# Two hybrid transformer layers on eight cores: attention in wide steps with its preparation in units, one-block-ahead convolution, router steps inside the output projection, loads reordered

## The diff under test

In attention a step takes 1024 queries (two score matmuls, one `exp` of 128x1024, two value matmuls), the score banks are two pairs, and the finished value banks are copied to SBUF (`oe`) before the reciprocal, which is done in pieces of 128 columns, one small operation per step. The preparation of the next head is cut into units spread evenly over the steps; k is squared on VectorE, `rk` gets its Ln and Exp once per head. Head 0 is prepared inside `out_proj(mixcf)`. The convolution matmuls of block k+1 are issued before the normalisation of block k. The sum-of-squares matmul of a norm follows one square behind. x is read after the modulation and `w_in` loads are issued, into four buffers that share no memory with theirs. The attention output weights are loaded at the start of attention, and `cast()` follows them. `moe_layer()` becomes a generator: its constants are made during the last head, 24 of its 32 transposing steps between the groups of the last output projection; the expert weight buffers are filled in another order.

```diff
         def stat(dc):
-            P.act(sq[:, dc % 2, 0:n], src[:, dc, t0s:t0s + n], AF.Square)
-            P.mm(ps[:, bk, 0:n], ones(), sq[:, dc % 2, 0:n], dc == 0, dc == 7)
+            if dc < 8:
+                P.act(sq[:, dc % 2, 0:n], src[:, dc, t0s:t0s + n], AF.Square)
+            if dc >= 1:
+                P.mm(ps[:, bk, 0:n], ones(), sq[:, (dc - 1) % 2, 0:n], dc == 1, dc == 8)
...
             w_in_next[0] = w_in_load(0)
+            xin = [P.alloc("xin", [128, D], F32) for _ in range(4)]
...
-        cast()
         cstreams = [(ypx, SEQ, 0, XBLK)] + ([] if last else [(ypc, CTX, SEQ, [(0, 256)])])
...
+        for k in range(len(cjobs)):
+            yp, goff, b0, n = cjobs[k]
+            conv_a(yp, b0, n, k)
+            if k >= 1:
+                conv_b(cjobs[k - 1][1], cjobs[k - 1][2], cjobs[k - 1][3], k - 1)
+            ada_rest()
...
+                def ka(bk, T=T, g0=g0, n=n):
                     for kc in range(2):
+                        P.mm(ps[0:64, bk, 0:n], wkn[:, kc, h, :], ckvn[:, kc, g0:g0 + n], kc == 0, kc == 1)
+                    kv = kf[hp][0:64, g0:g0 + n]
+                    P.copy(kv, ps[0:64, bk, 0:n])
+                    P.tt(T["sk"][:, 0:n], kv, kv, ALU.mult)
...
+                if hasq:
+                    un += [(qa, None), (qb, None), (ka, None), (va_, None), (qc, qd), (kb, None)]
...
             def tick(s_):
+                s_.k += 1
+                while s_.un and (s_.n - len(s_.un)) * s_.slots < s_.n * s_.k:
+                    s_.unit()
+                    return
...
+        p0 = Prep(0, 1)
+        out_proj(mixcf, w_out, None, 6, p0.unit)
+        P.release(mixcf, w_out)
+        w_outa = P.alloc("w_outa", [128, 4, D], BF16)
+        wload([w_outa[:, :, :]], [w_out_d[l, 0:512, :].rearrange("(k p) c -> p k c", p=128)], "w_outa")
+        cast()
...
-            qblocks = [(b0, n, list(range(18))) for (b0, n) in XBLK] + ([] if last else [(SEQ, 256, [16, 17])])
+            qblocks = [(0, 1024, list(range(18))), (1024, 1024, list(range(18)))] + ([] if last else [(SEQ, 256, [16, 17])])
...
-        cstep = (len(its) - 70) // 18
-        cat = set(range(5, 5 + 18 * cstep, cstep))
+        cstep = (len(its) - 36) // 18
+        cat = set(range(3, 3 + 18 * cstep, cstep))
...
-                bs = 2 + (t % 3)
-                P.mm(ps[:, bs, 0:nq], kf[hp][:, j * 128:(j + 1) * 128], qf[hp][:, q0:q0 + nq], True, True)
-                P.act(pt[t % 4][:, 0:nq], ps[:, bs, 0:nq], AF.Exp, scale=rk[hp][:, j:j + 1])
-                if t % 4 == 3 and (h + 1) in pend:
-                    pend[h + 1].tick()
+                bs = 2 + 2 * (t % 2)
+                nb_ = max(1, nq // 512)
+                for i_ in range(nb_):
+                    w_ = min(512, nq)
+                    P.mm(ps[:, bs + i_, 0:w_], kf[hp][:, j * 128:(j + 1) * 128], qf[hp][:, q0 + i_ * 512:q0 + i_ * 512 + w_], True, True)
+                if nb_ == 2:
+                    P.act(pt[t % 3][:, :].w(lambda a: a.rearrange("p (b c) -> p b c", b=2)), ps[:, bs:bs + 2, :], AF.Exp, scale=rk[hp][:, j:j + 1])
...
+                        P.copy(o_[:, 0:w_], ps[:, i_, 0:w_])
+                        rc = rec[0]
+                        c0 = q0 + i_ * 512
+                        for p_ in range(0, w_, 128):
+                            small.append(lambda o_=o_, rc=rc, p_=p_, no=no, do=do:
+                                         P.recip(rc[no:no + 64, p_ % 256:p_ % 256 + 128], o_[do:do + 64, p_:p_ + 128]))
...
+            if small:
+                small.pop(0)()
...
+        if last:
+            cast(len(casts))
+            next(moe)
+            for b in range(4):
+                out_proj(mixa, w_outa, b, 3, (lambda: next(moe)) if b >= 1 else None)
...
-        load_h(0)
-        load_h(1)
+        mbc = P.alloc("mbc", [128, D], F32)
+        bcast(mbc, lambda dc: mod[:, 40 + dc, 0:1])
         prep_h(0)
```

More of the change, by code:

```diff
@@ L467, in vcol @@
         return vecs[0:rows, c0:c0 + n]
[L469 to L482, removed]
     P.act(sc2[:, :, 0], vecs[:, 0:8], AF.Silu)
@@ L515, in app @@
             P.act(hout[:, dc, ho:ho + n], tv, AF.Identity, bias=shv(dc, j))
-        st = [(lambda d=dc: stat(d)) for dc in range(8)] + [rs]
+        st = [(lambda d=dc: stat(d)) for dc in range(9)] + [rs]
         st += [(lambda d=dc: app(d)) for dc in range(8)]
@@ L587, in moe_layer, with bcast @@
         sbc = P.alloc("sbc", [128, D], F32)
[L588 to L592, removed]
+        def bcast(dst, colf):
+            dgs = [P.alloc("dgs", [128, 128], F32) for _ in range(2)]
             for half in range(2):
-                bk = 4 + n_ % 2
-                n_ += 1
                 for q in range(4):
@@ L598, in moe_layer @@
                     P.ts(dgs[q % 2][:, :], identf[:, :], colf(dc), ALU.mult)
-                    P.mm(ps[:, bk, q * 128:(q + 1) * 128], onesf, dgs[q % 2][:, :], True, True)
-                P.copy(dst[:, half * 512:(half + 1) * 512], ps[:, bk, :], eng="act")
-        wb = [P.alloc("wb", [128, 12288], BF16) for _ in range(2)]
+                    P.mm(ps[:, 6 + half, q * 128:(q + 1) * 128], onesf, dgs[q % 2][:, :], True, True)
+                P.copy(dst[:, half * 512:(half + 1) * 512], ps[:, 6 + half, :], eng="act")
+            P.release(*dgs)
+        bcast(gbc, lambda dc: gsf[:, dc, 0:1])
+        bcast(sbc, lambda dc: mod[:, 24 + dc, 0:1])
+        yield
+        P.release(rope)
+        wb = [P.alloc("wb", [128, 12288], BF16)]
         wch = [P.chan("wb%d" % c) for c in range(NCH)]
@@ L609, in preload @@
                 P.dma("sp", wb[c][:, 0:6144], V(wsl_d[0:128, :], "D_w", c, c + 1), P.chan("wp%d" % c))
-        for c in range(2):
-            preload(c)
-        hrow = P.alloc("hrow", [128, 16, HROW], BF16)
+        preload(0)
+        hrow = P.alloc("hrow", [128, 16, HROW], BF16, top=True)
         hrf = lambda c: V(hrow[:, :, 1024:1032].ap.bitcast(F32)[:, :, c:c + 1], "SB", hrow.base, hrow.base + hrow.nbytes)
         xrow = [P.alloc("xrow", [128, D], F32) for _ in range(3)]
-        xnr = P.alloc("xnr", [128, D], F32)
+        xnr = [P.alloc("xnr", [128, D], F32) for _ in range(2)]
@@ L617, in moe_layer @@
         lgT = [P.alloc("lgT", [8, 512], F32) for _ in range(2)]
-        junk = P.alloc("junk", [128, 512], BF16)
-        ssq = P.alloc("ssq", [128, 16, 2], F32)
-        rst = P.alloc("rst", [128, 16], F32)
+        junk = P.alloc("junk", [128, D], BF16)
+        ssq = P.alloc("ssq", [128, 16], F32, top=True)
+        rst = P.alloc("rst", [128, 16], F32, top=True)
         P.memset(hrow[:, :, 1024:HROW], 0.0, eng="pool")
         cox = [P.chan("o_x%d" % i_) for i_ in range(3)]
-        for b in range(4):
-            for dc in range(8):
-                P.mm(ps[0:8, 6, :], rwg[:, dc, :], xT[:, dc, b * 512:(b + 1) * 512], dc == 0, dc == 7)
-            lt = lgT[b % 2]
[L627 to L637, removed]
@@ new lines, in moe_layer, with finish, norm_out @@
+        tail = []
+        def finish():
+            while tail:
+                tail.pop(0)()
+        def norm_out(tt_, xr):
+            xn = xnr[tt_ % 2]
+            P.stt(xn[:, :], xr[:, :], rst[:, tt_:tt_ + 1], gbc[:, :], ALU.mult, ALU.mult)
+            P.tt(hrow[:, tt_, 0:1024], xn[:, :], sbc[:, :], ALU.add, eng="pool")
+        for st_ in range(32):
+            yield
+            b, q, half = st_ // 8, st_ % 8 // 2, st_ % 2
+            tt_ = b * 4 + q
+            lt = lgT[b % 2]
+            xr = xrow[tt_ % 3]
+            if q == 0 and half == 0:
+                for dc in range(8):
+                    P.mm(ps[0:8, 6, :], rwg[:, dc, :], xT[:, dc, b * 512:(b + 1) * 512], dc == 0, dc == 7)
+                P.copy(lt[:, :], ps[0:8, 6, :])
+            bk = 3 + st_ % 3
+            for q4 in range(4):
+                dc = half * 4 + q4
+                P.transpose(ps[:, bk, q4 * 128:(q4 + 1) * 128], xT[:, dc, tt_ * 128:(tt_ + 1) * 128], identf[:, :])
+            P.copy(xr[:, half * 512:(half + 1) * 512], ps[:, bk, :], eng="act")
+            if half == 1:
@@ L642, in moe_layer @@
                 P.act(rs, rs, AF.Exp, scale=-0.5)
[L643 to L648, removed]
+                tail.append(lambda tt_=tt_, xr=xr: norm_out(tt_, xr))
+            else:
+                finish()
@@ L649, in moe_layer @@
+        finish()
+        P.release(xT, gbc, sbc, *xrow, *xnr, junk, *lgT)
+        wb += [P.alloc("wb", [128, 12288], BF16) for _ in range(4)] + [P.alloc("wb", [128, 6144], BF16)]
+        for c in (1, 2):
             preload(c)
@@ L770, in moe_layer @@
         P.fence("D_hs", 0, NSLOT, csc)
+        load_h(0)
+        load_h(1)
+        for c in range(3, NCH):
+            preload(c)
         for c in range(NCH):
@@ L905, in build @@
             w_in_next[0] = w_in_load(0)
+            xin = [P.alloc("xin", [128, D], F32) for _ in range(4)]
+            cx = [P.chan("xin%d" % i_) for i_ in range(4)]
+            tiles = [(x_d, i, xT, i * 128) for i in range(16)] + [(ctx_d, i, cT, i * 128) for i in range(2)]
```

(135 more changed lines are left out.)

165 lines of the change are left out of this document (68 added, 97 removed).

## What the kernel has to compute

```python
for l in range(2):                      # both streams: x (2048 tokens), ctx (256), D = 1024
    h = rmsnorm(x) * (1 + scale) + shift            # shift, scale, gate = silu(c) @ ada_w + ada_b
    cols = h @ w_in[l]                              # 1440 columns: cq 384 | ckv 256 | kr 32 | conv 512 | fourier 256
    q = rope(rmsnorm(rmsnorm(cq) @ w_uq))           # 8 heads of 96
    k, v = from rmsnorm(ckv) @ w_ukv, shared rope key
    attn = softmax(q k^T / sqrt(96)) @ v            # 2304 keys: x and ctx
    conv = silu(layernorm(depthwise31(a * sigmoid(g))))
    four = real(fft2(cols_fourier))
    x = x + gate * (concat(attn, conv, four) @ w_out)
    h = rmsnorm(x) * (1 + scale2) + shift2
    x = x + gate2 * (swiglu(h) if l == 0 else top2_of_8_experts(h))
# ctx goes the same way in layer 0; in layer 1 it only gives keys and values
```

## Baseline

| | |
|---|---|
| time, three runs | 4246.35 us median (4244.84 to 4509.96) |
| profiled execution, its own time | 4243.74 us |
| its span, slowest core (all: 4229.6 to 4242.7) | 4242.7 us |
| mean granted TensorE clock, by core | 0.898 to 0.913 |
| busy: PE / DVE / ACT / POOL | 3530.8 (83%) / 1568.6 (37%) / 1579.4 (37%) / 413.6 (10%) |
| chain that ended last | PE 68%, DVE 10%, ACT 9%, issue 8%, DMA 3% |

### Its profile

One profiled execution on the slowest core, in us unless ns is written; L12 is line 12 of the kernel. 1 busy time (PEld: TensorE's weight loads), 2 busy tenths in 40 slices (PEclk: granted clock), 3 DMA queues, 4 the chain that ended last, 5 costly groups with the idle time before them and its releaser, 6 DMA issues.

```text
span 4242.7 us, 60869 instructions; the slowest of 8 cores (4229.6 to 4242.7 us)
## 1 busy us (share of the span) xinstructions
PE 3530.8 (83%) x20731; PEld 1917.3 (45%) x20731; DVE 1568.6 (37%) x2660; ACT 1579.4 (37%) x3014; POOL 413.6 (10%) x442
## 2 busy tenths in 40 slices
PE   4667777777879999767777878838999999999998
PEld 3224322222224555322322222316777777777776
DVE  1333545444544444433444444551222222222222
ACT  2433267777551111243267778321111111111111
POOL 0000201100000000000101010021111111111111
PEclk5778888888989999877888889869999999999999
DMA  7115499992494962633399997161555345425111
GB/s 166 30 26 90 55 108 111 112 106 39 101 162 59 121 93 43 81 38 40 58 108 102 108 102 92 75 228 52 179 200 191 93 131 192 161 56 189 31 26 21
DMA packets 215899, 421.91 MB, mean 99 GB/s; under 512 B 31952, under 2 KB 152272, under 8 KB 207312
## 3 DMA queue, kind: packets, MB, share of 16 engines
q0 software_dynamic: 186432, 347.15, 50.2%
q1 hardware_dynamic: 29168, 70.85, 5.2%
HBM read 833.76 MB, written 192.73 MB: 242 GB/s over the span
## 4 chain that ended last, share of the span: by engine, by line
PE 68%; DVE 10%; ACT 9%; issue 8%; DMA 3%; DVEq 0%; POOL 0%; ACTq 0%; another core or an unknown queue 0%; SPq 0%; POOLq 0%
PE psall L242 68%; DVE rec L307 3%; ACT pt L269 3%; DVE t L296 2%; ACT sqq L269 1%; DVE tmp L296 1%; DMA w_in<-w_in 1%; ACT L269 1%; DMA adab<-ada_w 1%; ACT rs L269 1%; DMA xin<-x 1%; ACT sq L269 1%; PE psall L247 1%; DVE xT L296 1%; DVE kf L282 1%
## 5 line engine op out<-in xcount | busy, mean ns | idle before, releaser
L242 PE MATMUL psall<-hTt,wb 128*128 128x256 bf16 x8096 | 908.5, 273 | 9.0 <-ACT hTt L269 8.6
L242 PEld LDWEIGHTS psall<-hTt,wb 128*128 128x128 bf16 x8096 | 791.5, 98 | 129.3 <-issue 12.7
L269 ACT ACTIVATE pt<-psall,rk 128x512 bf16<-128x512 f32 x1168 | 697.5, 720 | 62.8 <-PE psall L242 58.6
L242 PE MATMUL psall<-pt,va 128*128 128x512 bf16 x1168 | 490.1, 420 | 234.7 <-ACT pt L269 189.0
L273 DVE TENSOR_TENSOR aT<-sg,psall 128x256 bf16<-128x256 f32 x506 | 213.1, 421 | 1020.0 <-PE psall L242 993.1
L269 ACT ACTIVATE sg<-psall 128x256 f32<-128x256 f32 (+1 forms) x524 | 203.9, 390 | 1016.2 <-PE psall L242 1004.4
L242 PE MATMUL psall<-qf,kf 96*128 96x512 bf16 x1168 | 491.7, 422 | 0.0
L242 PE MATMUL psall<-wb,aT 128*128 128x512 bf16 x2024 | 459.2, 379 | 0.0
L242 PEld LDWEIGHTS psall<-pt,va 128*128 128x128 bf16 x1168 | 122.9, 105 | 602.2 <-issue 574.6
L242 PE MATMUL psall<-hT,wr 128*128 128x512 bf16 (+1 forms) x1760 | 354.7, 361 | 11.1 <-ACT hT L269 10.7
L307 DVE RECIPROCAL rec<-psall 64x512 f32<-64x512 f32 (+1 forms) x72 | 228.8, 3177 | 195.7 <-PE psall L242 194.6
(11 more groups left out here) (227 smaller groups left out, 2995.8 us busy)
## 6 DMA issues: line engine op xcount, KB each, us to landing
wsc<-moe_w_gate POOLq DMA_DIRECT2D x40, 1024.0 KB, 58.8
wsc<-moe_w_up POOLq DMA_DIRECT2D x40, 1024.0 KB, 67.9
wsc<-moe_w_down POOLq DMA_DIRECT2D x40, 1024.0 KB, 76.4
wb<-wsc SPq DMA_DIRECT2D x5, 3072.0 KB, 20.0
adab<-ada_w POOLq DMA_DIRECT2D x8, 1536.0 KB, 14.4
hs<-zt SPq DMA_DIRECT2D x23, 520.0 KB, 23.8
hld<-hs SPq DMA_DIRECT2D x23, 520.0 KB
xin<-x SPq DMA_DIRECT2D x16, 512.0 KB, 3.4
```

What stands on the lines that cost most here:

```text
L242: return s.op("pe", lambda: nc.tensor.matmul(out.ap, lhsT=lhsT.ap, rhs=rhs.ap, start=start, stop=stop), reads=[lhsT, rhs], writes=[out])
L269: return s.op("act", lambda: nc.scalar.activation(out=out.ap, in_=in_.ap, func=func, **kw), reads=rd, writes=wr)
```

## A guess before measuring

Attention was taken as bound by hand-offs between TensorE, ScalarE and VectorE, none full. Attention 249 + head 0 30 + modulation wait 35 + w_in 20 + router 50 + square sums and convolution 35 = 419 us; 4246 - 419 gave about 3830, range 3730 to 3960.

## On the chip

Faster: a run takes 7.2% less time than it did.

| | before | after |
|---|---|---|
| time | 4244.84, 4246.35 us | 3935.06, 3942.57, 3942.71 us |
| ratio, 95% interval | | 0.928 (0.9254 to 0.9307) |
| span of the profiled execution | 4242.7 us | 3941.5 us |
| mean granted TensorE clock, by core | 0.898 to 0.913 | 0.932 to 0.939 |

The change makes the kernel about 7.2% faster: 301 us between the two profiled spans, where 419 us were forecast.

The account below looks back on a forecast made before the run.

Parts of the forecast that it names:

- Attention was expected to give 249 us: Attention, both layers: 14 us less for each of 16 heads, 224 us, plus 25 us for layer 0's larger stalls.
- 57 us a head instead of 71: One attention head: 71.0 us read off the chain between two successive heads of layer 1, expected to fall to 57 us.
- an exp of 1024 columns at 1.15 us: ScalarE in attention: 36 wide exps a head, 41 us, instead of 72 at 0.606 us, 43.6 us; about 9 us preparation stays.
- two waits for bank copies: Attention: the reciprocal no longer holds a value bank, but each of two blocks a head waits for two bank copies.
- strongest way to the other side: Casts packed into shorter attention delay weights and first experts, denser attention lowers the clock: about 4290 us; within 2% 0.03, slower 0.02.
- The router was expected to give 50 us: Router, ending in 56.7 us of waiting: 50 us back, mostly from steps hidden in the output projection.
- The earlier load of the input weights: Kernel start: about 20 of the 42.3 us wait for w_in go, its load no longer waiting for x buffers.
- The wait of 35.4 us for the modulation weights: Outside attention: this wait goes, since no cast stands before the modulation weights; 35 us in the sum.
- The delayed square sums and the convolution order: Outside attention: the later sum-of-squares matmuls and the reordered convolution together give about 35 us.
- The preparation of head 0 inside the output projection: Output projection before attention: preparing head 0 there gives 15 us a layer, 30 us.
- The clock was feared to fall: Attention: denser work lowers the granted clock, which with late casts would eat all the gain, about 4290 us.

## Review

### Why the prediction was right in direction and too hopeful in size

The main cause of the measured outcome: attention became 276 us shorter (1132.2 to 856.2 us over both layers), and about 124 us of that were given back, because the background conversion of the expert weights now needs longer than attention lasts. Moving four of the 18 conversions of layer 0's attention loop into the SwiGLU took the kernel from 3942 to 3876 us, and moving four of layer 1's to earlier stages as well took it to 3829 us, with no change to the attention steps. The new preparation of the heads together with the early release of the value banks (the PSUM banks that collect the products with `v`) gave 199 of the 276 us, the wide steps the other 77. What went is waiting between the engines: TensorE's waits for exps fell from 94.6 to 10.9 us in layer 0 and from 94.4 to 3.5 us in layer 1.

**Direction and time.** 3830 us were forecast, with 3730 to 3960 as the range; 3942 came out, near its upper end, 0.928 of before. The forecast gain was 419 us, the measured one 301.

**Attention was expected to give 249 us and gave 276: close in size, with a large wait left out.** The forecast was 57 us a head instead of 71, from an exp of 1024 columns at 1.15 us and two waits for bank copies, against old waits for exps and for reciprocals that hold the value banks. The exp added 1.07 us of busy time, and a head of layer 1 takes 51.5 us (412.2/8). The 71 us were one head's, read off the chain; the mean over layer 1 was 67.8 us (542.7/8). In layer 1 TensorE had waited for no product of a reciprocal, so freeing the banks alone, in the old kernel, gave 44 us in layer 0, 19 us in layer 1, and left 84.7 us of waits for exps in layer 0. What the forecast did not name is why those exps were late: ScalarE stood idle 88.2 us in layer 0 and 94.3 us in layer 1 before the small operations on `rk`, waiting for VectorE, and was busy with preparation besides. The new preparation has no such wait, and ScalarE works 363 and 352 us instead of 433 and 417. That this carries most of the gain is argued from the waits; no run changed `rk` alone. New preparation and free banks together gave 199 us, three times the release alone. The wide exp, which the forecast put first, adds the last 77 us in attention, and in this kernel nothing to the whole: with steps of 512 the time was 3943 and 3949 us. With wide steps the early release is needed: with the long reciprocals put back, attention grows by 245 us.

**The step that failed: the conversions had no term in the sum.** The forecast named them only as its "strongest way to the other side": packed into a shorter attention, they might hold up weights and experts. They held up the weights of the SwiGLU and the router, at a price of 124 us, and that they would be late could be worked out from the old trace. There the bursts of five or six conversions began at 502, 647, 802 and 958 us, 17 conversions in 456 us or 26.8 us each, so 19 of them need about 510 us; and the forecast itself put attention of layer 0 at some 450 us (589.5 less 8 x 14 and 25). Measured after the change, the 19th went out 505 us after the first, against an attention of 444 us. GpSimd, which issues all weight loads in program order, stood still until 951 us, and the first SwiGLU weights, needed at 933 us, landed at 1030 us: a new wait of 97 us and a stage 98.8 us longer. With four conversions fewer the stage took 48.5 us instead of 142.6; of these 94 us, 67 reached the end.

**The router was expected to give 50 us and took 25.5 us more.** The sum counted router steps hidden in the last output projection. They are hidden, but the writes of x's rows to DRAM landed in 14.9 us instead of 2.7 while conversions drained, with three row buffers to wait in. With the conversions spread over both layers the writes landed in 2.6 us and the same code took 163.8 us, 30 us less than before the change. So the hiding is worth some 30 us, not 50, and the backlog cost 55.

**Smaller terms.** The earlier load of the input weights was forecast to give 20 us, and the stage up to the first projection gave 13.6: x and the weights are now under way together, a tile of x lands in 14.6 us (median) instead of 3.4, and the first one alone shows 35 us of DMA in the chain instead of 9.6. The wait of 35.4 us for the modulation weights is gone, but the convolution stage of layer 0 shortened by 26 us; with the other layer unchanged (80.4 to 80.0 us), the new order of the convolution itself gave nothing that shows. The delayed square sums and the convolution order were put at 35 us together; the two projections, where the square sums act, gave 36 us each, 71 together, at a granted clock of 0.82 instead of 0.76. No run took this part alone. The preparation of head 0 inside the output projection was forecast at 30 us and the stages that hold it gave 28.4.

**The clock was feared to fall and rose.** The granted clock in attention of layer 0 went from 0.87 to 0.96 of the 2.4 GHz level, with TensorE busy 377 of 444 us instead of 447 of 590. With the direct reciprocals, where TensorE waits more, it is 0.85. Lower clock and more waiting go together in all three, but no run changed the one without the other. So of the 276 us about 132 are less idle time of TensorE and about 144 less busy time (some of it records that the trace lacks), and what the higher clock gave of these is open.

### What to carry to other kernels

When a stage that hides background transfers gets shorter, add up the transfers that it hides: their number times the interval at which the trace shows them going out. Where that is more than the new stage, look at the next load on the same queue: here 505 us of conversions in a stage of 444 us made it 65 us late and, once issued, slow to land. Judge parts of a change with that limit out of the way: the wide steps were worth 0 us behind the backlog and 67 us once it was gone, and freeing the banks was worth 64 us alone. Before pricing a wait of TensorE for ScalarE, ask what ScalarE itself was waiting for: the 94 us of waits for exps hid 88 us in which ScalarE waited for VectorE.

### What the runs showed of the hardware that had not been expected

- GpSimd issued 18 conversion transfers (15 of 1 MB and 3 of 0.5 MB) in 15 us and then nothing for 149 to 161 us, with no semaphore named; the SwiGLU weights, behind them in program order, waited as well. With four conversions fewer in the loop it issued the last ones from 790 us on and then waited only for attention to end.
- Transfers issued by SyncE slow down with GpSimd's: the same 512 KB write took 2.6 to 2.7 us or 12.6 to 14.9 us (medians) to land, by whether conversions were still draining.
- A reciprocal of 64x512 read from PSUM takes 3355 ns, one of 64x128 read from SBUF 941 ns: in four pieces it costs 12% more VectorE time (3764 against 3355 ns) plus a copy of 682 ns, and with wide steps it still saves 245 us, since the bank is free after the copy.
